# Feed-forward input, first step: seven products instead of eight for the third pair of weight tiles

**Profile.** One profiled execution on the slowest core, in us unless ns is written; L12 is line 12 of the kernel. 1 busy time (PEld: TensorE's weight loads), 2 busy tenths in 40 slices (PEclk: granted clock), 3 DMA queues, 4 the chain that ended last, 5 costly groups with the idle time before them and its releaser, 6 DMA issues.

```text
span 2130.2 us, 30211 instructions
## 1 busy us (share of the span) xinstructions
PE 2118.2 (99%) x10098; PEld 1775.8 (83%) x10098; DVE 1750.3 (82%) x2295; ACT 1396.2 (66%) x1617; POOL 224.1 (11%) x314
## 2 busy tenths in 40 slices
PE   9999999999999999999999999999999999999998
PEld 9988888888888888888888888888888888888886
DVE  6578788666666599999899898988989999998976
ACT  6465455455544677766767677768778777877565
POOL 2021433201000000000000000000000111110000
PEclk9999999999999999999999999999999999999999
DMA  8666555676565699889988887877788888887664
GB/s 266 181 195 202 157 157 159 181 221 178 179 188 182 185 251 254 252 247 249 256 262 244 227 247 224 236 220 217 229 242 242 243 245 246 233 230 228 201 193 139
DMA packets 225344, 462.76 MB, mean 217 GB/s; under 512 B 14712, under 2 KB 14816, under 8 KB 225120
## 3 DMA queue, kind: packets, MB, share of 16 engines
q1 hardware_dynamic: 208608, 402.70, 59.5%
q0 software_dynamic: 15744, 55.65, 15.0%
q10 hardware_dynamic: 896, 3.15, 0.4%
HBM read 409.01 MB, written 3.16 MB: 193 GB/s over the span
## 4 chain that ended last, share of the span: by engine, by line
PE 96%; DVE 2%; ACT 1%; DMA 0%; issue 0%; DVEq 0%; ACTq 0%
PE gp L2148 34%; PE gp L2080 33%; PE mx L2148 13%; PE gp L2171 8%; PE gp L2175 4%; PE mx L2428 1%; PE mx L2312 1%; DVE w_lo L1324 1%; PE mx L2477 1%; DMA raw<-w_ffn_out_in 0%; PE mx L2315 0%; PE mx L2112 0%; PE mx L2309 0%; PE mx L2364 0%; PE mx L2408 0%
## 5 line engine op out<-in xcount | busy, mean ns | idle before, releaser
L734 ACT ACTIVATE w_hi<-raw 128x1024 fp32r<-128x1024 f32 x759 | 796.9, 1056 | 539.5 <-PE gp L2080 257.3
L1324 DVE TENSOR_TENSOR w_lo<-raw,w_hi 128x1024 fp32r<-128x1024 f32 x663 | 808.1, 1232 | 237.1 <-ACT w_hi L734 224.3
L2080 PE MATMUL gp<-w_hi,a_hi 128*128 128x512 f32 x576 | 229.9, 399 | 0.0
L2148 PE MATMUL gp<-w_hi,a_hi 128*128 128x512 f32 x585 | 228.1, 390 | 0.0
L2148 PE MATMUL gp<-w_lo,a_hi 128*128 128x512 f32 x585 | 227.7, 389 | 0.0
L2148 PE MATMUL gp<-w_hi,a_lo 128*128 128x512 f32 x585 | 227.6, 389 | 0.0
L2080 PE MATMUL gp<-w_lo,a_hi 128*128 128x512 f32 x576 | 224.6, 390 | 0.0
L2080 PE MATMUL gp<-w_hi,a_lo 128*128 128x512 f32 x576 | 224.3, 389 | 0.0
L682 POOL DMA_DIRECT2D low<-raw x96 | 81.2, 846 | 1230.1 <-ACT low L741 1230.1
L1567 DVE TENSOR_TENSOR t_lo<-t_sum,t_hi 128x1536 fp32r<-128x1536 f32 x102 | 178.9, 1754 | 10.6 <-ACT t_hi L870 7.5
L870 ACT ACTIVATE t_hi<-t_sum 128x1536 fp32r<-128x1536 f32 x102 | 150.8, 1478 | 5.2 <-PE gp L2148 5.2
(11 more groups left out here) (437 smaller groups left out, 4319.0 us busy)
## 6 DMA issues: line engine op xcount, KB each, us to landing
raw<-a_w_in_in SPq DMA_DIRECT2D x192, 512.0 KB, 5.1
raw<-w_ffn_in_in SPq DMA_DIRECT2D x176, 512.0 KB, 5.4
raw<-w_in_in SPq DMA_DIRECT2D x175, 512.0 KB, 3.7
low<-raw POOLq DMA_DIRECT2D x96, 512.0 KB, 6.6
raw<-w_ffn_out_in SPq DMA_DIRECT2D x88, 512.0 KB, 5.7
raw<-a_w_out_in SPq DMA_DIRECT2D x64, 512.0 KB, 4.7
raw<-w_out_in SPq DMA_DIRECT2D x32, 512.0 KB, 4.2
raw<-w_proj_a_in SPq DMA_DIRECT2D x16, 512.0 KB, 4.0
```

The lines of the kernel that those rows point to most:

```text
L734: act.activation(w_hi[:, place], raw[:, slot], ACT.Copy).then_inc(hi_ready, 1)
L1324: dve.tensor_tensor(w_lo[:, slot], raw[:, slot], w_hi[:, place], ALU.subtract).then_inc(lo_ready, 1)
L2080: ins = pe.matmul(out_, stat, mov, start=start, stop=last and p == 2, skip_group_check=True)
L2148: ins = pe.matmul(out_, stat[sp_], mov[mp], start=start and p == 0, stop=stop and p == 2, skip_group_check=True)
```

**Old kernel.**

| what | value |
|---|---|
| median of 3 runs | 2131.62 us |
| profiled execution, its own time | 2131.76 us |
| its span in the trace | 2130.2 us |
| TensorE matmul busy | 2118.2 us (99%) |
| VectorE busy | 1750.3 us (82%) |
| ScalarE busy | 1396.2 us (66%) |
| share of TensorE in the chain that ended last | 96% |

**Reference program.**

```python
x = x + jnp.einsum('btd,de->bte', merged, w_out[l])
h = rms_norm(x, norm_ffn[l])
gate_up = jnp.einsum('btd,df->btf', h, w_ffn_in[l])      # 2048 -> 2 * 5632
ff_gate, ff_up = jnp.split(gate_up, 2, axis=-1)
x = x + jnp.einsum('btf,fd->btd', jax.nn.silu(ff_gate) * ff_up, w_ffn_out[l])
```

**Change tried.** In the first step of the feed-forward input pair 2 (units 4 and 5) is taken by seven products as well. As it is now the first pair of its step in that form, it is the one that opens the shared banks: the wait ahead of bank 0 is for 12 of the 16 tiles of the operand instead of all 16, and ahead of bank 3 (the fifth of the seven products, written before bank 2) a wait on `s_summed` for the last turned rows is added. The weight sums of pair 2 come, by the rules of the two helpers, ahead of VectorE's work on unit 4 (`t_sum`) and behind both engines' work on unit 5 (`t_hi`, `t_lo`).

```diff
-MIXED_FIRST = (4, 6)
+MIXED_FIRST = (2, 4, 6)
...
                     elif k == Y_FIRST:
                         pe.wait_ge(sv_copied, G)
                         pe.wait_ge(tile_hi, G + TURN_Y)
+                    elif k == FFN_IN:
+                        pe.wait_ge(op_ready, op0[k] + 12)
                     else:
                         pe.wait_ge(op_ready, op0[k] + DT)
...
                 three(gp[:, 1, 0], s4_, wt(s1, 1), u == 0, False).then_inc(unit_used, 1)
                 pe.wait_ge(t_lo_ready, pairs(k, i, n + 1))
+                if k == FFN_IN and isinstance(i, int) and i == 0 and first:
+                    pe.wait_ge(s_summed, sums_of(3, TURN_H2))
                 if k == FFN_IN and u == 0:
                     pe.wait_ge(tile_hi, i + (TURN_FF - 1))
```

**Forecast.** TensorE was taken to bound the kernel; a 3.05 us wait, with 0.68 us of matmuls saved, came to 2.4 us lost, so 2131.6 + 2.4 = 2134.0 us, range 2132.4 to 2135.0.

**Outcome.** Run time stayed within half a per cent, up by 0.19%.

The changed kernel took 2135.89 us (median of 17 runs, 2134.12 to 2138.05) against 2131.82 us before (17 runs, 2131.39 to 2132.93): a ratio of 1.0019, 95% interval 1.0012 to 1.0025, or about 4.1 us lost. The range given ended at 2135.0 us.

A forecast was written before the change was run, and what follows sets the result against it.

The forecast's parts named there:

- The cause that was forecast: Pair 2, ahead of bank 3: TensorE waits 3.05 us, 749.84 to 752.9, for VectorE's sums, 1.4 us later behind t_hi.
- Wait less saving: Pair 2 of feed-forward input: new wait against three matmuls saved, 0.68 us; 2.4 us lost in all.
- the one behind the wait: End of pair 2: after the wait TensorE does the last nine matmuls in 2.04 us, ending at 754.95 instead of 752.56.
- The sum: Pair 2: wait of 3.05 us, then nine matmuls in 2.04 us; 2.4 us lost, with nothing behind it giving that back.
- within 0.2%: Whole kernel: time stays within 0.2% of before, chance 0.93, with a loss of 0.11% reckoned.
- a second late operand: Pair 3's low part or pair 4's sums come late: TensorE waits another 2 to 3 us, 2136.5 us; over 0.2% slower 0.06.

**Why the prediction was wrong.**

- **The cause that was forecast was the right one.** The prediction said that TensorE, which bounds the kernel at 99% busy, would stand in front of the fourth shared PSUM bank until VectorE had made the sums of the last 512 rows of x, 3.05 us, because ScalarE now makes the high part of the new weight sums (t_hi) first, which puts those sums back by 1.4 us. The trace after shows a wait of 3.03 us and a shift of 1.4 us, and three fewer matmuls. Wait less saving is 2.5 us (3.19 us in starts of matmuls, less 0.68). With VectorE reading the rows one unit sooner, and all the added work kept, the kernel took 2131.76 us against 2131.80 us before the change. So beyond this wait and what follows it the added work costs no more than the 0.7 us that the three matmuls save; in that trace it costs 0.5 us, nearly all of it a wait for a transfer that ScalarE now prepares later.
- **The step that failed is the one behind the wait**: "then does the last nine matmuls in 2.04 us", that is, at the spacing of before. In the trace after they took 754.32 to 758.30, 3.98 us, and the next pair of weight tiles was slow at its start too, because the granted clock had fallen to 0.50 (1.2 GHz), and matmuls started 0.427 instead of 0.227 us apart. The sum priced a wait at its own length. In three traces of the changed kernel the half clock cost 2.9, 1.6 and 1.6 us (14, 8 and 9 intervals, less the same number at 0.2268 us), where the sum had nothing.
- **The main cause of the measured outcome** is thus one wait of 3.0 us of TensorE with its aftermath: about 2.5 us net for the wait, and about 1.6 us in the median for the clock, 4.1 together. The 1.6 us are what the median leaves beyond the wait; two of the three traces show the same. With the gap filled by twelve matmuls that serve no purpose, and the sums just as late, the clock stayed full and the kernel took 2134.34 us, 1.6 us less than the changed kernel's 2135.89. A wait put alone into the kernel before showed the same: 4.2 us of standing cost 6.7 us, with 5.5 us of work at half clock behind it.
- **The range was too narrow above for the same reason.** The length of the slow stretch differs from execution to execution (5.9, 3.2 and 3.4 us with the same 3.0 us gap). Before the change 17 runs span 1.5 us, after it 3.9 us. Not all of the spread is the clock's: 29 further runs of the kernel before span 2.8 us, all at a mean clock of 0.999. The fastest three of the 17, 2134.12 to 2134.35 us at a mean clock of 0.999, are where the forecast without a clock was, 2134.0; the slowest, 2138.05 us, has 0.997. That those three had no slow stretch at all is inferred from time and mean clock; no trace shows one.
- **That the loss stayed within 0.2%, as was given a chance of 0.93, owes something to luck.** The reasoning was for a loss of 0.11%; the measured one is 0.19%, and the same kernel run again lost 0.20%.
- **The rival that was named, a second late operand, did not occur.** The forecast's strongest way to a larger loss, 2136.5 us by a second wait, for the low part of the next pair or the weight sums of the one behind it, gave nearly the measured time, but by a cause that isn't there: from the new wait on, the trace after shows no second wait that the trace before lacks.
- The Trainium skill, "TensorE: Matmul & The Clock Gate", Part 1, section "What's actually happening", says that the throttled state is the default and activity releases it, with two levels, half and full; the traces here agree on the two levels, with 0.50 and 1.00 and spacings of 0.427 and 0.227 us, and on the clock rising again under dense work. That half is the default no trace here shows; in the first 5 us of the trace after the granted clock reads 1.00. It also says that the count of slow matmuls at a kernel's start differs between runs of one kernel; here the count behind a wait in the middle of one does so too, with 14, 8 and 9 slow intervals.

**What to carry to other kernels.**

Where TensorE is the bound, a wait is not priced at its length alone: one of 1.5 us cost about 2 us in the median with the clock full in its trace, 3.0 us drew 1.6 to 2.9 us more behind it, and 4.2 us drew 2.7 us more in its trace. Each of these lengths comes from one to three traces, and nothing was measured between 1.5 and 3.0 us. So when a change adds a wait to a dense stretch, first look for what the awaited engine could do sooner; here moving one step of VectorE's program gave back the whole loss. And to find such a loss read the spacing of the matmuls and the granted clock in the few us behind the wait, as the busy share stays at 99%.

**What the runs showed of the hardware that was not expected.**

The clock's fall isn't tied to the moment of standing: with the same gap of 3.0 us it fell 0.8 us before the gap's end (estimated from the mean clock of 0.87 over 3.0 us, with 1.00 and 0.50 as the two levels), about 0.2 us before its end (mean 0.98 over 2.9 us), or 1.1 us after dense work had begun again (mean 1.00 over the gap, then 0.50). Once it had fallen, 3.2 to 5.9 us of dense matmuls passed before it rose, though TensorE was never idle in them. What sets the moment is left open by these runs. ScalarE was not slowed with TensorE: the high part of pair 4's weight sums, made within the slow stretch of the changed kernel (at 758.75 us), took 1.47 us as before the change.
